# RG-LRU stage: a squared on VectorE instead of a second exponential, and two gate units between a channel's two convolutions

## The edit

The exponential that made q = a*a goes from ScalarE. VectorE squares a instead (`lru_square`), once the remaining exponential is done, and the square root on ScalarE waits for that square. TensorE does the first two gate units of a block between its two convolutions (for the first block, ahead of the gates), ScalarE does their gelus ahead of the first tanh, and the second gelu waits for the second convolution, whose input it overwrites. On VectorE the eviction of a block's second convolution moves behind the squares of the block before it. The constant for the removed exponential goes, and the other one is made earlier.

```diff
...
@@ -1039,9 +1038,10 @@
             for p in range(8):
                 if p >= 1:
                     lru_conv(2 * p)
+                gate_units(p, 0)
+                if p >= 1:
                     lru_conv(2 * p + 1)
                 lru_gates(2 * p)
-                gate_units(p, 0)
                 gate_units(p, 2)
                 lru_gates(2 * p + 1)
 
...
@@ -1266,7 +1266,7 @@
                     dve.tensor_tensor(out=lt[2], in0=lt[0], in1=lt[1], op=ALU.add).then_inc(s_lc_dve, 1)
                 elif k == 6:
                     dve.wait_ge(s_lc_dve, 4)
-                    dve.tensor_scalar(out=c8, in0=lt[2], scalar1=-8.0, scalar2=None, op0=ALU.mult).then_inc(s_lc_dve, 1)
+                    dve.tensor_scalar(out=hc8, in0=lt[2], scalar1=-4.0, scalar2=None, op0=ALU.mult).then_inc(s_lc_dve, 1)
                 elif 8 <= k <= 15:
 
                     cc = k - 8
...
@@ -1302,10 +1302,6 @@
                 chunk_norm(g, 16)
 
 
-            dve.wait_ge(s_lc_dve, 4)
-            dve.tensor_scalar(out=hc8, in0=lt[2], scalar1=-4.0, scalar2=None, op0=ALU.mult).then_inc(s_lc_dve, 1)
-
-
             def bc16(ap):
                 return ap.unsqueeze(2).to_broadcast([128, 8, 16])
 
...
@@ -1324,6 +1320,12 @@
                 dve.wait_ge(s_thi, k + 1)
                 dve.wait_ge(s_xr, k + 1)
                 dve.scalar_tensor_tensor(out=iB[k % 4], in0=iB[k % 4], scalar=1.0, in1=xr32[k % 2], op0=ALU.add, op1=ALU.mult).then_inc(s_ib, 1)
+
+            def lru_square(k):
+                dve.wait_ge(s_ae, k + 1)
+                if k >= 2:
+                    dve.wait_ge(s_u, k - 1)
+                dve.tensor_tensor(out=qq[k % 2], in0=rA[k % 3], in1=rA[k % 3], op=ALU.mult).then_inc(s_sq2, 1)
 
             def lru_scan(k):
                 cc = k // 2
...
@@ -1365,14 +1367,12 @@
                                   op=ALU.add).then_inc(s_me_dve, 1)
             lru_xr(1)
             dve.wait_ge(s_me_act, 1)
-            dve.wait_ge(s_lc_dve, 14)
             dve.scalar_tensor_tensor(out=lm, in0=zm[:, 0], scalar=1.0, in1=bc16(hc8), op0=ALU.add, op1=ALU.mult).then_inc(s_me_dve, 1)
             dve.wait_ge(s_yT, 32)
             dve.scalar_tensor_tensor(out=im, in0=zm[:, 1], scalar=1.0, in1=xm, op0=ALU.add, op1=ALU.mult).then_inc(s_me_dve, 1)
             lru_ib(0)
             lru_xr(2)
             lru_ib(1)
-            lru_xr(3)
             dve.wait_ge(s_me_dve, 5)
             dve.wait_ge(s_me_act, 4)
             dve.tensor_tensor(out=im, in0=im, in1=qm, op=ALU.mult).then_inc(s_me_dve, 1)
...
@@ -1381,15 +1381,20 @@
                 dve.tensor_tensor_scan(out=hm[:, cc, :], data0=am[:, cc, :], data1=im[:, cc, :], initial=0.0, op0=ALU.mult, op1=ALU.add).then_inc(s_hm, 1)
             for p in range(1, 8):
                 k = 2 * p
+                lru_square(k - 2)
+                lru_square(k - 1)
+                lru_xr(k + 1)
                 lru_scan(k - 2)
                 lru_scan(k - 1)
                 lru_ib(k)
                 if p < 7:
                     lru_xr(k + 2)
                 lru_ib(k + 1)
-                if p < 7:
-                    lru_xr(k + 3)
-            for slot in range(4):
+            for slot in range(2):
+                ssd_add(slot)
+            lru_square(14)
+            lru_square(15)
+            for slot in range(2, 4):
                 ssd_add(slot)
             lru_scan(14)
             lru_scan(15)
...
@@ -1617,15 +1622,13 @@
 
                 o = GRP[j + 1][0] - 16
                 act.wait_ge(s_gmm, 4 * cc + j + 1)
+                if j == 1:
+                    act.wait_ge(s_xc, 2 * cc + 2)
                 act.activation(out=yT_lru[:, cc, o:o + 512], in_=P[(6, 7, 0, 1)[j]][:, :], func=AF.Gelu_apprx_tanh).then_inc(s_gate, 1)
 
-            def lru_exps(k):
+            def lru_exp(k):
                 p = k // 2
                 act.wait_ge(s_thr, k + 1)
-                if k >= 2:
-                    act.wait_ge(s_u, k - 1)
-                act.activation(out=qq[k % 2], in_=rA[k % 3], func=AF.Exp, scale=c8[:, p:p + 1], bias=c8[:, p:p + 1]).then_inc(s_qe, 1)
-                act.wait_ge(s_qe, k + 1)
                 act.activation(out=rA[k % 3], in_=rA[k % 3], func=AF.Exp, scale=hc8[:, p:p + 1], bias=hc8[:, p:p + 1]).then_inc(s_ae, 1)
 
             act.wait_ge(s_k[1], 16)
...
@@ -1665,21 +1668,23 @@
             act.activation(out=zm, in_=zm, func=AF.Tanh).then_inc(s_me_act, 1)
             for p in range(8):
                 k = 2 * p
+                gate_gelu(p, 0)
+                gate_gelu(p, 1)
                 lru_tanh(k)
-                for j in range(4):
-                    gate_gelu(p, j)
+                gate_gelu(p, 2)
+                gate_gelu(p, 3)
                 lru_tanh(k + 1)
                 if p == 0:
                     act.wait_ge(s_me_dve, 4)
                     act.activation(out=am, in_=lm, func=AF.Exp).then_inc(s_me_act, 1)
                     act.activation(out=qm, in_=lm, func=AF.Exp, scale=2.0).then_inc(s_me_act, 1)
-                lru_exps(k)
-                lru_exps(k + 1)
+                lru_exp(k)
+                lru_exp(k + 1)
                 if p == 0:
                     act.wait_ge(s_me_act, 3)
                     act.activation(out=qm, in_=qm, func=AF.Sqrt, scale=-1.0, bias=1.0).then_inc(s_me_act, 1)
                 for kk in (k, k + 1):
-                    act.wait_ge(s_qe, kk + 1)
+                    act.wait_ge(s_sq2, kk + 1)
                     act.activation(out=qq[kk % 2], in_=qq[kk % 2], func=AF.Sqrt, scale=-1.0, bias=1.0).then_inc(s_sqv, 1)
 
 
```

More of the change, by code:

```diff
@@ L167, in build @@
         hc8 = carve(M_TL + 576, [128, 8], F32)
-        c8 = carve(M_TL + 608, [128, 8], F32)
         lt = [carve(M_TL + 672 + 32 * k, [128, 8], F32) for k in range(3)]
@@ L298, in build @@
         s_thi = sem("tanh_i")
-        s_qe = sem("q_exp")
+        s_sq2 = sem("a_squared")
         s_ae = sem("a_exp")
```

## The computation

```python
g_lru, x_lru = ...                      # two column blocks of rmsnorm(h) @ w_in
xr = causal_dwconv(x_lru, conv_w, conv_b)          # 4 taps, 1024 channels
xb = xr.reshape(bsz, seqlen, 16, 64)
r = sigmoid(einsum('btni,nij->btnj', xb, wa) + ba)
i = sigmoid(einsum('btni,nij->btnj', xb, wx) + bx)
log_a = -8.0 * r * softplus(-lam)
a = exp(log_a)
u = sqrt(-expm1(2.0 * log_a)) * (i * xr)           # sqrt(1 - a*a) * i * xr
h = associative_scan(a, u)                         # h[t] = a[t] h[t-1] + u[t]
y = gelu(gate) * h
return rmsnorm(y, norm_w)
```

## Baseline

| what | value |
|---|---|
| time, median of 3 runs | 1190.65 us (1188.71 to 1192.77) |
| the profiled execution | 1190.32 us, span 1188.6 us |
| cores | 1183.3 to 1188.6 us |
| granted TensorE clock, by core | 0.979 to 0.986 |
| TensorE busy | 1095.4 us (92%) |
| VectorE busy | 591.6 us (50%) |
| ScalarE busy | 480.4 us (40%) |
| GpSimd busy | 273.3 us (23%) |
| TensorE's share of the chain that ended last | 84% |

### Profiler output for the unedited kernel

The page is one execution under the profiler, slowest core; times in us unless marked ns, Lnnn a source line. Parts: engine busy times, 40 slices in busy tenths (PEclk is TensorE's granted clock), DMA queues, the critical chain, the costliest instruction groups (busy, mean ns, idle before and its releaser), DMA issues.

```text
span 1188.6 us, 18949 instructions; the slowest of 8 cores (1183.3 to 1188.6 us)
## 1 busy us (share of the span) xinstructions
PE 1095.4 (92%) x6237; PEld 535.8 (45%) x6354; DVE 591.6 (50%) x812; ACT 480.4 (40%) x867; POOL 273.3 (23%) x265
## 2 busy tenths in 40 slices
PE   2899989999899899898979999999999999999996
PEld 1455455544455444343435554444444444444442
DVE  4654177721488727776845563333333333335566
ACT  5426646664466549888613362111111111112221
POOL 6900068810478532332310000000000000000000
PEclk9899989999899989999989999999999999999999
DMA  9642200000411271110196009104400280001112
GB/s 217 157 65 30 36 2 2 1 1 5 52 20 20 37 181 32 18 18 24 65 201 145 2 19 138 22 1 58 76 1 1 32 129 1 1 1 54 71 72 88
DMA packets 41660, 62.22 MB, mean 52 GB/s; under 512 B 5456, under 2 KB 31056, under 8 KB 41568
## 3 DMA queue, kind: packets, MB, share of 16 engines
q0 software_dynamic: 29920, 28.87, 17.9%
q1 hardware_dynamic: 11648, 32.14, 8.5%
HBM read 81.49 MB, written 8.39 MB: 76 GB/s over the span
## 4 chain that ended last, share of the span: by engine, by line
PE 84%; DVE 5%; issue 5%; DMA 3%; ACT 2%; DVEq 0%; POOL 0%; SPq 0%; ACTq 0%; POOLq 0%
PE P L1091 13%; PE P L1097 13%; PE P L1113 12%; PE P L1004 5%; PE P L788 4%; PE P L700 4%; PE P L974 4%; PE P L772 4%; PE P L807 4%; PE P L693 3%; PE P L996 3%; PE P L943 3%; PE P L952 2%; DMA arena<-w_in 2%; PE P L957 2%
## 5 line engine op out<-in xcount | busy, mean ns | idle before, releaser
L1718 ACT ACTIVATE arena<-P 128x512 f32<-128x512 f32 x88 | 52.3, 597 | 338.8 <-PE P L1091 338.8
L1449 DVE TENSOR_TENSOR arena<-arena,P 128x512 bf16<-128x512 f32 x88 | 60.5, 688 | 232.1 <-PE P L1097 225.9
L1113 PE MATMUL P<-arena 128*128 128x512 bf16 x690 | 157.2, 378 | 10.8 <-DVE arena L1457 9.4
L1091 PE MATMUL P<-arena 128*128 128x512 bf16 x691 | 165.3, 379 | 1.2 <-DVE arena L1417 0.5
L1097 PE MATMUL P<-arena 128*128 128x512 bf16 x688 | 164.8, 379 | 0.8
L1457 DVE TENSOR_TENSOR arena<-arena,P 128x512 f32<-128x512 f32 x128 | 86.9, 686 | 52.5 <-PE P L1113 52.4
L1113 PEld LDWEIGHTS P<-arena 128*128 128x128 bf16 x704 | 64.5, 97 | 101.1 <-issue 35.9
L1097 PEld LDWEIGHTS P<-arena 128*128 128x128 bf16 x704 | 68.9, 98 | 83.1
L1091 PEld LDWEIGHTS P<-arena 128*128 128x128 bf16 x704 | 68.7, 98 | 83.0 <-issue 0.6
L660 POOL DMA_DIRECT2D arena<-w_gate x4 | 3.7, 914 | 338.0 <-PE P L1113 222.3
L641 POOL TENSOR_TENSOR arena<-arena 128x1024 bf16<-128x1024 f32 x16 | 44.4, 2773 | 113.0 <-DVE arena L1341 113.0
(11 more groups left out here) (196 smaller groups left out, 1731.2 us busy)
## 6 DMA issues: line engine op xcount, KB each, us to landing
arena<-x SPq DMA_DIRECT2D x32, 512.0 KB, 7.5
out<-arena SPq DMA_DIRECT2D x16, 512.0 KB, 2.6
arena<-w_in POOLq DMA_DIRECT2D x12, 512.0 KB, 8.2
arena<-w_out SPq DMA_DIRECT2D x8, 512.0 KB, 6.6
arena<-w_in POOLq DMA_DIRECT2D x3, 1024.0 KB, 11.8
arena<-w_gate POOLq DMA_DIRECT2D x2, 1536.0 KB, 15.7
arena<-w_up POOLq DMA_DIRECT2D x2, 1536.0 KB, 24.8
arena<-w_down POOLq DMA_DIRECT2D x2, 1536.0 KB, 32.4
```

The lines of the kernel that those rows point to most:

```text
L1091: mm = pe.matmul(P[bg][:, :], lhsT=wgs[sl][:, kc, f * 128:(f + 1) * 128], rhs=u2T[:, kc, tg * 512:(tg + 1) * 512], start=kc == 0, stop=kc ...
L1113: mm = pe.matmul(P[4 + dh][:, :], lhsT=hb[:, f, j * 128:(j + 1) * 128], rhs=wds[sl][:, f, dh * 512:(dh + 1) * 512], start=f == 0, stop=f = ...
L1449: dve.tensor_tensor(out=hb[:, f, :], in0=sgb[step % 2], in1=P[2 + step % 2][:, :], op=ALU.mult).then_inc(s_hf, 1)
L1718: act.activation(out=sgb[step % 2], in_=P[step % 2][:, :], func=AF.Silu).then_inc(s_sg, 1)
```

## A guess before measuring

TensorE was taken to bound the kernel where the change acts, with one hole in every block. The terms 11.6 - 2 + 1 made 10.6 us saved, hence 1180 us, between 1176.5 and 1185.

## Timing with the edit

The kernel now needs 0.96% less time.

The changed kernel takes 1179.09 us, median of 4 runs (1178.04 to 1180.13), against 1189.78 us of the kernel before, median of 4 runs beside it (1188.71 to 1192.77). The ratio is 0.9904, 95% interval 0.9886 to 0.9921: 10.7 us faster, by the interval 9.4 to 13.6. The profiled execution took 1178.92 us, with a span of 1177.2 us on core 0, which was the slowest here; in the trace before it was core 4.

A forecast was written before the change was run, and what follows sets the result against it.

The forecast's parts named there:

- The hole: Second convolution's 1.68 us wait on TensorE for the eviction of banks 0 and 1; gone in seven blocks, saving 11.6 us.
- ScalarE down to 14.5 us a block, VectorE up to 15.8, both below TensorE: Each block: ScalarE loses two exponentials, VectorE gains two squares of 1.23 us; both stay below TensorE's 17.4 us.
- The first block: Squares behind the meta tokens' eight small scans, root behind the squares: ScalarE and the eviction late once, 2 us lost.
- The end: Last gates to last root: two exponentials leave ScalarE's chain, two adds and two squares precede the first product; 1 us gained.
- The way to the other side: Both squares slowed beside GpSimd's multiply in each block: VectorE needs about 19.6 us, kernel about 1196 us; slower given 0.05.

## Looking back

### Why the prediction was right, and which terms were off

The kernel was 10.7 us faster (1189.78 to 1179.09 us, ratio 0.9904, interval 0.9886 to 0.9921), where 10.6 us, to 1180 us, were forecast.

The main cause is the one forecast: the second convolution of a block used to wait 1.68 us for VectorE to empty banks 0 and 1, and with two gate units between the convolutions that wait is gone. A block went from 19.08 to 17.24 us, with TensorE busy throughout. It is shown, not argued: with TensorE's new order alone, both exponentials still on ScalarE, the kernel took 1177.21 us (ratio 0.9898, interval 0.9883 to 0.9914), and with the square on VectorE alone, in the old order, 1188.69 us (ratio 0.9997, interval 0.9985 to 1.0009).

Point by point:

- **The hole, 7 x 1.65 = 11.6 us forecast.** The step was right and its size small: the block lost 1.84 us, 12.9 us for seven. TensorE's need was read from its busy time, 17.43 us a block, but it needs 17.24. Eight matmuls of a convolution that start behind the wait stand as 1.89 us in the chain that ended last, and as 1.73 where they follow other work, so the busy time itself held about 0.16 us of the hole. The rest is the stretch that was read: it ends 2.15 us past the last gates (573.68 to 575.83), in the out-projection's matmuls; three wholly steady blocks in the old order have 52.20 us, 17.40 each.
- **ScalarE down to 14.5 us a block, VectorE up to 15.8, both below TensorE.** They measure 14.6 and 15.6. But the forecast did not ask whether the filled hole needed the two lost exponentials. It did not: with all four exponentials a block kept, ScalarE was busy for 98% of the block and the block was still 17.24 us. In these runs the exponentials matter only with the gelus moved ahead of the first tanh: the order and the gelus' move without the square took 1183.6 us, as the last gates then waited 0.73 us a block for that tanh and a block took 18.21 us. So in this change the square pays for the gelus' move, and the move itself buys nothing that the times show: the whole change with the gelus behind the tanh took 1177.13 us (ratio 0.9902).
- **The first block, 2 us off, for squares that stand behind the scans of the meta tokens (16 tokens ahead of the sequence, done once, there).** It lost 1.6 us (18.84 instead of 17.24 us), and the chain was the one forecast: the scans, two squares (2.34 us), the eviction, and TensorE waiting 1.45 us for it. But leaving the squares out does not spare it: with the order alone the first block took 19.24 us, 0.4 more, since two more exponentials then stand ahead of the meta tokens' root, for which the scans wait. Both kernels moved this one eviction from ahead of those scans to behind them; whether the new order with the eviction left ahead would save the 1.6 us was not tried. The forecast had nothing for the block after it, which lost 0.2 us (17.44): its last gates start right behind a tanh of ScalarE that reads the bank they write.
- **The end, 1 us gained, with two exponentials off ScalarE's chain and two squares on VectorE's.** It measures 1.1 us (29.40 to 28.31 us from the last gates to the out-projection's first matmuls). With the load of residual rows taken off, the end is 23.44 us before, and 23.44 and 23.45 in the two kernels that keep the exponentials, against 22.27, 22.28 and 22.64 in the three kernels with squares: this term is the square's own.
- **The way to the other side, squares slowed beside GpSimd's multiply.** None was slow: the squares of three blocks took 1.22 us on average, and they run while GpSimd is idle. The slow instruction at the end of the stage, which adds one to a tanh and multiplies by the convolution, is there again: it starts at 564.51, inside a multiply of GpSimd (563.22, 2.83 us), and takes 2.62 us. The Trainium skill, "SBUF — State Buffer", section "Who interferes with whom", says that a VectorE instruction with two inputs in SBUF contends with a GpSimd instruction that reads SBUF, and that the order of issue decides which of the two blocks. The 2.62 us, against 1.22 on average for the same instruction in the steady blocks, agree.

The terms as the traces have them, 12.9 for the blocks less 1.6 for the first and 0.2 for the second, and 1.1 for the end, make 12.2 us, 1.6 more than forecast. The spans of the two profiled executions differ by 11.4 us (1188.6 and 1177.2), as the rest of the kernel took 0.8 us longer in the one after; no run shows why. The difference of the medians, 10.7, has an interval of 9.4 to 13.6, which holds the 12.2 as it holds the forecast. So the mechanism was right, and that forecast and median lie 0.1 us apart is in part luck.

### What to carry to other kernels

When an engine is nearly full and has one short wait in each repeat, put independent work that is already there between the two ends of the wait; here that alone brought the whole gain that the times show (1177.21 us against 1179.09 for the whole change), and no work had to be taken from anyone. Before work is moved off a second engine, ask whether any wait of the limiting engine ends on it: 2.5 us a block off ScalarE, which was busy for 89% of the block, shortened no block in the old order (19.08 us with and without). Read what the limiting engine needs in a repeat from instructions that follow other work: here its busy time held 0.16 us of the wait in each block.

### What the runs showed of the hardware

ScalarE's loads of a function table took 1.28 us each, three in a block, and the next instruction started at once: a load from 495.41 to 496.69 us in the kernel after had its exponential at 496.71. The Trainium skill, "ScalarE: Activation LUTs", section "What ACT_TABLE_LOAD costs", gives about 1283 ns for the load, which agrees, and about 2.66 us in all for a switch with a drain of about 1380 ns; here the switch, from the end of the tanh at 495.39 to the exponential, took 1.32 us, and the measurement decides. With the page's drain added three times a block, ScalarE's 16.9 us in the order alone would be an estimated 21, more than TensorE's 17.24; the trace shows that it fits.

In these kernels the load of the root's table stands behind the wait of the root that it serves: it came 0.69 us late for VectorE's square in the whole change, and 0.89 us with the gelus behind the tanh, though the table does not depend on the square.
